# First-stage Fourier weights loaded as float32 by SyncE and cast by VectorE, and unit evictions moved between mask products

### Which function is being tuned?

```python
def hybrid_layer(x, mem, g_norm, w_in, rpb, g_mem, w_mem_kv, w_f_out, w_na_out, w_ca_out, w_out):
    h = rmsnorm(x, g_norm)
    z = h @ w_in                                                       # (B, S, 5888)
    u_f, gate_f, qkv_na, gate_na, q_ca, gate_ca, g_merge = jnp.split(z, cuts, axis=-1)
    y_f = (fourier_mix(u_f) * jax.nn.silu(gate_f)) @ w_f_out          # FFT2 over positions, 4 groups of 96 channels
    o_na = neighborhood_attention(q, k, v, rpb)                        # 6 heads of 64, window 8 x 16
    y_na = (o_na * jax.nn.silu(gate_na)) @ w_na_out
    kv = rmsnorm(mem, g_mem) @ w_mem_kv                                # 256 memory tokens
    o_ca = memory_attention(q_ca, k_mem, v_mem)                        # 4 heads of 64
    y_ca = (o_ca * jax.nn.silu(gate_ca)) @ w_ca_out
    gm = jax.nn.sigmoid(g_merge)
    merged = gm[0] * y_f + gm[1] * y_na + gm[2] * y_ca
    return x + merged @ w_out
# then a final rmsnorm; x_prompt (8, 8192, 1024), x_sample (16, 4096, 1024), all float32
```

### What was edited?

Three things. First, Wf1 is no longer loaded and cast by two transfers of GpSimd's queue: two transfers at the head of SyncE's queue bring it as float32 into a new buffer, and VectorE casts it in eight pieces, two ahead of the loop over k and the rest inside it. In SyncE's queue the constants, x and the source of Wv (before in ScalarE's queue) follow, without the waits for Wf1 and Wv that stood ahead of the later x loads. Second, around the first tile: the scaling of Wv stands behind the first HS copy, u's first product stands ahead of v's, v's waits for the eight pieces of Wv one by one, and ScalarE squares the first two tiles between its Wp evictions, behind a square of one column that has no other use. Third, in the main stage's unit tiles VectorE evicts the unit after the first mask product and not after the second.

```diff
--- before.py
+++ after.py
@@ -250,6 +250,7 @@
         US = ring('us', [o_M + 75712 + 800 * i for i in range(2)], [128, 392], BF16)
         Wv = at('Wv', o_M + 81856, [128, 8, 384], BF16)
         WVS = at('wvs', o_L, [128, 8, 384], F32)
+        WF32 = at('wf32', o_L + 20480, [128, 8, 384], F32)
         GC = ring('gc', [o_M + 58080 + 3136 * i for i in range(2)], [128, 2, 2, 392], BF16)
         YN = ring('yn', [o_M + 64352 + 1568 * i for i in range(2)], [128, 4, 196], BF16)
         YM = ring('ym', [o_M + 67488 + 1568 * i for i in range(2)], [128, 4, 196], BF16)
@@ -306,7 +307,7 @@
 
         s_const, s_f1, s_gnb = sem('const_loaded'), sem('f1_loaded'), sem('gn_gf_loaded')
         s_id, s_wf1, s_wkv, s_win = sem('ident_loaded'), [sem('wf1_loaded%d' % i) for i in range(2)], sem('wkv_loaded'), sem('win_loaded')
-        s_wvs, s_wv = sem('wv_loaded'), sem('wv_scaled')
+        s_wvs, s_wv, s_wfc = sem('wv_loaded'), sem('wv_scaled'), sem('wf1_cast')
         s_rt = [sem('rt_loaded%d' % i) for i in range(2)]
         s_wg = [sem('gate_weights_loaded%d' % i) for i in range(6)]
         s_wb, s_wo = [sem('branch_weights_loaded%d' % i) for i in range(3)], sem('wo_loaded')
@@ -327,11 +328,10 @@
         t_ea, t_ed = sem('t_evicted_act'), sem('t_evicted_dve')
         t_pb = [sem('t_bank_done%d' % i) for i in range(2)]
         k_pe, k_ea, k_ed = sem('kv_done'), sem('kv_evicted_act'), sem('kv_evicted_dve')
-        s_vone = sem('vmt_ones')
         s_kmd = [sem('kmd_stored%d' % i) for i in range(3)]
         s_vmd = [sem('vmd_stored%d' % i) for i in range(3)]
         s_cset = sem('mh_set')
-        s_ones, s_p5 = sem('vs_ones'), sem('p5_zero')
+        s_ones, s_p5 = sem('ones_set'), sem('p5_zero')
         m_xe = sem('xe_loaded')
         m_xp = [sem('xp_loaded%d' % i) for i in range(4)]
         m_tp = sem('hTp_transposed')
@@ -369,8 +369,7 @@
             pe.wait_ge(s_id, 32)
             for k in range(9):
                 if k < 8:
-                    if k % 4 == 0:
-                        pe.wait_ge(s_wf1[k // 4], 16)
+                    pe.wait_ge(s_wfc, k + 1)
                     W(pe, p_te, k - 1)
                     for g in range(4):
                         mm = pe.transpose(out=bkT[6 + k % 2][0:96, g, :], in_=Wf1[:, k, g * 96:(g + 1) * 96], identity=ident)
@@ -392,17 +391,19 @@
         def pe_V(pe, u):
             a = NPJ[u]
             pe.wait_ge(a_ht, u + 1)
-            if a == 0:
-                pe.wait_ge(s_wv, 8)
-                pe.wait_ge(p_we, 16)
             W(pe, a_ve, a)
             for k in range(8):
+                if a == 0:
+                    pe.wait_ge(s_wv, k + 1)
                 mm = pe.matmul(bk[4][:, 0:384], lhsT=HS[u % 2][:, k, :], rhs=Wv[:, k, :], start=(k == 0), stop=(k == 7))
             mm.then_inc(a_v, 1)
 
         def pe_proj(pe, u):
             a = NPJ[u]
             W(pe, a_u, a - 1)
+            if a == 0:
+                pe.wait_ge(a_ht, u + 1)
+                pe.wait_ge(p_we, 16)
             for k in range(8):
                 mm = pe.matmul(bk[2 + a % 2][:, 0:392], lhsT=HS[u % 2][:, k, :], rhs=Wp[:, k, :], start=(k == 0), stop=(k == 7))
             mm.then_inc(a_pj, 1)
@@ -478,13 +479,15 @@
                     pe_T(pe, u + 1)
                 else:
                     pe_Tp(pe, 0)
+                if u == 0:
+                    pe_proj(pe, 0)
                 if not IS_MEM[u]:
                     pe_V(pe, u)
                 if u >= 1 and not IS_MEM[u - 1]:
                     pe_G(pe, u - 1)
                 if u == NTILE - 1:
                     pe_Tp(pe, 1)
-                if not IS_MEM[u]:
+                if u >= 1 and not IS_MEM[u]:
                     pe_proj(pe, u)
                 elif u % 2:
                     pe_kv(pe, MEM_PAIR.index(u // 2))
@@ -594,12 +597,13 @@
                 act.activation(out=KMT[mi % 2][:, hp, :], in_=bk[6 + hp][:, 0:256], func=AF.Copy).then_inc(k_ea, 1)
 
         def act_spectral(act):
-            act.dma_start(out=WVS, in_=w_in[:, 1536:1920].rearrange("(k p) n -> p k n", p=128)).then_inc(s_wvs, 16)
-            act_square(act, 0)
-            act_square(act, 1)
+            act.wait_ge(s_cset, 2)
+            act.activation(out=SSF[0], in_=mh[:, 0:1], func=AF.Square)
             act.wait_ge(s_const, 32)
             for k in range(8):
                 act_wp(act, k)
+                if k in (4, 6):
+                    act_square(act, k // 2 - 2)
             act_square(act, 2)
             act_square(act, 3)
             for u in range(NTILE):
@@ -661,25 +665,34 @@
             for ck in range(2):
                 dve.wait_ge(k_pe, 4 * mi + 2 + ck + 1)
                 if ck == 0:
-                    dve.wait_ge(s_vone, 2)
+                    dve.wait_ge(s_ones, 6)
                     if mi == 2:
                         dve.wait_ge(s_vmd[0], 16)
                 dve.tensor_copy(out=VMT[mi % 2][:, ck, :, 0:64], in_=bk[6 + ck][:, 0:256].rearrange("p (h d) -> p h d", h=4)).then_inc(k_ed, 1)
 
+        def dve_cast(dve, k):
+            if k % 4 == 0:
+                dve.wait_ge(s_wf1[k // 4], 16)
+            dve.tensor_copy(out=Wf1[:, k, :], in_=WF32[:, k, :]).then_inc(s_wfc, 1)
+
         def dve_spectral(dve):
             dve.memset(mh, -0.5).then_inc(s_cset, 1)
             dve.memset(ep, EPS).then_inc(s_cset, 1)
+            for k in range(2):
+                dve_cast(dve, k)
             for k in range(8):
+                if k + 2 < 8:
+                    dve_cast(dve, k + 2)
                 dve.wait_ge(p_t, k + 1)
                 W(dve, p_w, k - 1)
                 dve.tensor_copy(out=WFT[k % 2], in_=bkT[6 + k % 2][0:96, 0:4, :]).then_inc(p_te, 1)
             dve_xb(dve, 0)
             dve_xb(dve, 1)
             dve.wait_ge(s_const, 32)
+            dve_H(dve, 0)
             dve.wait_ge(s_wvs, 16)
             for k in range(8):
                 dve.tensor_scalar(out=Wv[:, k, :], in0=WVS[:, k, :], scalar1=gn_t[:, k:k + 1], scalar2=None, op0=ALU.mult).then_inc(s_wv, 1)
-            dve_H(dve, 0)
             for u in range(NTILE):
                 if u + 1 < NTILE:
                     dve_H(dve, u + 1)
@@ -745,16 +758,13 @@
 
         def pool_spectral(pool):
             pool.dma_start(out=ident, in_=cst['ident'][:, :]).then_inc(s_id, 16)
-            for i in range(2):
-                pool.dma_start(out=Wf1[:, 4 * i:4 * i + 4, :], in_=w_in[512 * i:512 * i + 512, 0:384].rearrange("(k p) n -> p k n", p=128)).then_inc(s_wf1[i], 16)
-                if i == 0:
-                    pool.dma_start(out=cs96, in_=cst['cs96'][:, :]).then_inc(s_id, 16)
+            pool.dma_start(out=cs96, in_=cst['cs96'][:, :]).then_inc(s_id, 16)
             for k in 'ps':
                 pool.dma_start(out=F1[k], in_=cst['f1_' + k][:, :]).then_inc(s_f1, 16)
             for m in VS:
                 pool.memset(m[:, :, :, 64:65], 1.0).then_inc(s_ones, 1)
             for m in VMT:
-                pool.memset(m[:, :, :, 64:65], 1.0).then_inc(s_vone, 1)
+                pool.memset(m[:, :, :, 64:65], 1.0).then_inc(s_ones, 1)
             pool.wait_ge(s_cset, 2)
             for v in range(NPAIR):
                 pool.wait_ge(a_sq, 2 * v + 2)
@@ -812,12 +822,12 @@
                     sp.dma_start(out=g[:, :, s_, :], in_=gd[kind][k0:k0 + 4].rearrange("(k p) c h -> (p c) k h", p=2)).then_inc(s_g, 16)
 
         def sp_spectral(sp):
-            x_load(sp, 0)
+            for i in range(2):
+                sp.dma_start(out=WF32[:, 4 * i:4 * i + 4, :], in_=w_in[512 * i:512 * i + 512, 0:384].rearrange("(k p) n -> p k n", p=128)).then_inc(s_wf1[i], 16)
             sp.dma_start(out=gn_t, in_=gn[:, :]).then_inc(s_const, 16)
             sp.dma_start(out=gmm_t, in_=gmm[:, :]).then_inc(s_const, 16)
-            for i in range(2):
-                sp.wait_ge(s_wf1[i], 16)
-            sp.wait_ge(s_wvs, 16)
+            x_load(sp, 0)
+            sp.dma_start(out=WVS, in_=w_in[:, 1536:1920].rearrange("(k p) n -> p k n", p=128)).then_inc(s_wvs, 16)
             for v in range(1, 4):
                 x_load(sp, v)
             for v in range(NPAIR + 2):
@@ -1275,9 +1285,9 @@
                     dve.wait_ge(m_xl[(i - 1) % 2], 16 * ((i - 1) // 2 + 1))
                     dve.scalar_tensor_tensor(out=xl[:, 0:512], in0=bk[BX], scalar=0.25, in1=xl[:, 0:512], op0=ALU.mult, op1=ALU.add).then_inc(m_r, 1)
                 dve_mask(dve, n, 0)
-                dve_mask(dve, n, 1)
                 if i in MAIN_UNIT:
                     evict_unit2(dve, 'd', MAIN_UNIT[i])
+                dve_mask(dve, n, 1)
                 if 4 <= f + 1 < NT_ALL:
                     dve_eps_x(dve, f + 1)
                 dve_unit(dve, i, 3)
```

### What did one profiled run look like?

One profiled execution on the slowest core, in us unless ns is written; L12 is line 12 of the kernel. 1 busy time (PEld: TensorE's weight loads), 2 busy tenths in 40 slices (PEclk: granted clock), 3 DMA queues, 4 the chain that ended last, 5 costly groups with the idle time before them and its releaser, 6 DMA issues.

```text
span 4012.3 us, 103786 instructions; the slowest of 8 cores (4000.5 to 4012.3 us)
## 1 busy us (share of the span) xinstructions
PE 3904.8 (97%) x34545; PEld 2346.3 (58%) x35056; DVE 2441.9 (61%) x4453; ACT 1930.2 (48%) x3930; POOL 332.7 (8%) x604
## 2 busy tenths in 40 slices
PE   7998999999999999999999999999999999999998
PEld 5665555555555555555555555555555555555554
DVE  4555556666666666666666666666666666665665
ACT  5555544444444444444444444444444444444443
POOL 2221200000000000000000000000000000000000
PEclk9999999999999999999999999999999999999999
DMA  9999963444443543444443443344444434434432
GB/s 239 256 253 286 283 148 99 113 106 105 113 109 93 119 108 99 115 104 106 111 98 86 104 104 93 90 103 98 89 99 103 100 86 103 99 92 94 104 84 66
DMA packets 595005, 487.31 MB, mean 121 GB/s; under 512 B 458624, under 2 KB 528064, under 8 KB 585920
## 3 DMA queue, kind: packets, MB, share of 16 engines
q1 hardware_dynamic: 537872, 363.56, 38.2%
q0 software_dynamic: 32400, 83.46, 7.6%
q10 hardware_dynamic: 24224, 33.63, 2.5%
HBM read 291.90 MB, written 106.37 MB: 99 GB/s over the span
## 4 chain that ended last, share of the span: by engine, by line
PE 90%; DMA 3%; DVE 3%; issue 2%; ACT 2%; SPq 0%; DVEq 0%; ACTq 0%; POOL 0%; POOLq 0%
PE ps L866 42%; PE ps L872 11%; PE ps L929 11%; PE ps L901 10%; PE ps L400 4%; PE ps L407 4%; PE ps L1066 3%; PE ps L911 2%; DVE tr L1206 2%; DMA x<-xs 2%; ACT tr L1092 1%; PE ps L389 1%; PE ps L969 1%; PE ps L469 1%; DMA gd_s<-gs 1%
## 5 line engine op out<-in xcount | busy, mean ns | idle before, releaser
L866 PE MATMUL ps<-Win,hT 128*128 128x384 bf16 (+1 forms) x8831 | 1854.8, 355 | 16.1 <-issue 2.9
L866 PEld LDWEIGHTS ps<-Win,hT 128*128 128x128 bf16 x9216 | 860.6, 98 | 764.0 <-issue 4.1
L1206 DVE SCALAR_TENSOR_TENSOR tr<-tr,ps 128x512 f32<-128x512 f32 x512 | 352.0, 687 | 781.0 <-PE ps L901 673.6
L872 PE MATMUL ps<-hT,Win 128*128 128x128 bf16 x8192 | 519.4, 219 | 2.7 <-ACT Pn L1138 1.3
L872 PEld LDWEIGHTS ps<-hT,Win 128*128 128x128 bf16 x8192 | 480.5, 98 | 62.1 <-issue 3.1
L929 PE MATMUL ps<-Wo,mT 128*128 128x512 bf16 x2032 | 480.0, 379 | 0.0
L1092 ACT ACTIVATE tr<-ps 128x512 f32<-128x512 f32 x512 | 307.0, 600 | 147.1 <-PE ps L866 127.7
L1092 ACT ACTIVATE ta<-ps 128x512 f32<-128x512 f32 x256 | 153.2, 599 | 443.6 <-PE ps L866 288.2
L929 PEld LDWEIGHTS ps<-Wo,mT 128*128 128x128 bf16 x2032 | 198.9, 98 | 239.6
L1138 ACT ACTIVATE Pn<-ps 128x512 bf16<-128x512 f32 x512 | 260.1, 588 | 8.0 <-PE ps L911 8.0
L1206 DVE SCALAR_TENSOR_TENSOR ta<-ta,ps 128x512 f32<-128x512 f32 x256 | 174.7, 682 | 119.1 <-ACT ta L1092 118.8
(11 more groups left out here) (142 smaller groups left out, 4747.8 us busy)
## 6 DMA issues: line engine op xcount, KB each, us to landing
x<-xp SPq DMA_DIRECT2D x32, 1024.0 KB, 9.7
x<-xs SPq DMA_DIRECT2D x32, 1024.0 KB, 15.0
xl<-xp SPq DMA_DIRECT2D x64, 512.0 KB, 3.4
yp<-xl POOLq DMA_DIRECT2D x64, 512.0 KB, 3.6
xe<-xs SPq DMA_DIRECT2D x64, 512.0 KB, 4.2
xl<-xs SPq DMA_DIRECT2D x64, 512.0 KB, 3.7
ys<-xl POOLq DMA_DIRECT2D x63, 512.0 KB, 3.5
xe<-xp SPq DMA_DIRECT2D x60, 512.0 KB, 4.3
```

Source lines behind the costliest of these rows:

```text
L866: mm = pe.matmul(bk[bank][:, 0:n_], lhsT=h[:, k, :], rhs=Win[k][:, col:col + n_], start=(k == 0), stop=(k == 7))
L872: mm = pe.matmul(bk[bank][:, ch * 128:(ch + 1) * 128], lhsT=Win[k][:, col + ch * 128:col + (ch + 1) * 128], rhs=h[:, k, :], start=(k == 0) ...
L1206: dve.scalar_tensor_tensor(out=dst, in0=dst, scalar=1.0, in1=bk[BY], op0=ALU.add, op1=ALU.mult).then_inc(m_m, 1)
```

### How long did it take before?

| what | value |
| --- | --- |
| time, median of 3 executions | 4281.65 us (4015.67 to 4680.94) |
| the profiled execution: its own time, its span | 4013.83 us, 4012.3 us |
| spans of the 8 cores | 4000.5 to 4012.3 us |
| granted TensorE clock, mean of each core | 0.995 to 0.996 |
| busy share of the span: PE, DVE, ACT, POOL | 97%, 61%, 48%, 8% |
| chain that ended last: PE, DMA, DVE, issue, ACT | 90%, 3%, 3%, 2%, 2% |
| DMA rate, first 45 us | 223 GB/s |
| Wf1, a piece (GpSimd's queue, cast in flight), issue to landing | 14.5 us |
| cs96 (GpSimd's queue), issue to landing | 13.6 us |
| float32 source of Wv (ScalarE's queue), 1536 KB, issue to landing | 16.3 us |

### What did the forecast say?

TensorE was taken to carry 90% of the chain that ended last; about 6 us from the start and 6 from the unit tiles took 4013.8 us to 4002, with a range of 3990 to 4285 us.

### What happened to the run time?

The kernel needs nearly the same time, 0.32% less.

| | before | after |
| --- | --- | --- |
| median of 12 executions | 4017.95 us | 4005.69 us |
| lowest | 4015.67 us | 4001.13 us |
| the profiled execution: its time, its span | 4013.83, 4012.3 us | 4006.64, 4005.1 us |
| spans of the 8 cores, mean | 4006.7 us | 3996.7 us |

The ratio after to before is 0.9968, with a 95% interval from 0.9957 to 0.9979: about 12.9 us less, between 8 and 17. Some executions of both kernels have a die at a lower granted clock and take up to 4681 us; the ratio leaves them out.

A forecast was written before the change was run, and what follows sets the result against it.

The forecast's parts named there:

- two gains of 6 us: Kernel start and main stage's unit tiles: about 6 us each, together 12 us off the profiled 4013.8.
- The likeliest time, 4002 us: Whole kernel: 4013.8 us of the profiled execution minus 12, 0.3% less; 0.91 for a change within 2%.
- TensorE's wait in 16 unit tiles: Main stage, ahead of the second scores: 0.4 us idle each, 6.1 in all, removed by moving one mask product behind the evictions.
- The start: Ahead of v's first product: it comes near 23 us instead of 29.02, about 6 us gained.
- The transposes of Wf1: TensorE's first work: starts near 9.5 us instead of 16.84, with Wf1's 1.5 MB landed by 8 to 9 us.
- The weight steps on TensorE: After the transposes begin: eight casts and two squares stretch the steps from 7.7 to some 10 us, ending near 20.
- Taking the scaling of Wv out of the line: VectorE before the first product: scaling runs behind the HS copy, under u's product, minus 2.7 us.
- That the start reaches the end: From first product to kernel end: all of the 6 us gained arrives, as TensorE has no other long wait in this stretch.
- The feared other side: Start: shared queue lands Wv near 20 us or later, casts stretch steps to 1.5 us, no earlier first product; about 4018 us.

### Why was the prediction right?

The prediction said 0.3% less, from two gains of 6 us, one at the start and one in the unit tiles. Measured is 0.32% less (ratio 0.9968, interval 0.9957 to 0.9979). Its two causes are those of the outcome; both sizes were off, in opposite directions, and that they nearly cancel is luck. The range of 3990 to 4285 us was far wider than the change and would have held almost any outcome. The likeliest time, 4002 us, was counted from one execution of 4013.8 us, which lies below all twelve of the comparison (lowest 4015.67); so the median after, 4005.7 us, stands 4 us above the forecast although more was gained than the forecast 12 us.

**The main cause: TensorE's wait in 16 unit tiles.** The prediction read that in 16 tiles of the main stage TensorE idled 0.4 us ahead of its second scores, that VectorE's last unit eviction released it, and that one mask product ahead of the eviction made it late. With only that order changed in the kernel before, the waits were gone from the profile, the stretch from the first to the last unit product fell from 1397.8 to 1390.9 us in the mean (1390.7 to 1391.2 over the cores), and the mean core took 7.5 us less; in the kernel after the stretch is 1390.5. So this part is worth 7 us and not 6.1. The profile's idle time understated it: 0.37 us of idle stood in the row, but the scores start 0.44 us earlier after their unit. The end that the profile gives the matmuls before them is a modelled one; without the wait the scores start at 1919.70 us, 0.07 us ahead of that modelled end at 1919.77. Sixteen times 0.44 is 7.0.

**The start: the first product on x's first tile came earlier by 3.8 us, not 6.** The prediction's own three terms (transposes 7.3 us earlier, weight steps 2.3 us longer, scaling 2.7 us out of the line) add up to 7.7 us and not to the 6 that it gave, with no term for the difference. Measured, they are these.
- The transposes of Wf1 were forecast at 9.5 us, gated by the landing of Wf1. They started at 11.4 on the profiled core, 11.9 in the mean (17.4 before): 5.6 us gained, not 7.3. The first half of Wf1 was there in time, as VectorE's casts began at 6.85 us; the second half landed at 10.9, behind the forecast of 8 to 9, but no cast waited for it. The gate was the cosine table cs96, 18.4 KB in GpSimd's queue, which took 8.8 us from issue to landing beside the large loads and held the first transpose on every core. This is the step that failed: the prediction named both loads as the old wait, but timed the large one alone and gave the small table, still in GpSimd's queue, no time of its own. The identity, ahead of it in that queue, landed at 9.5 us, so by these landings an earlier cs96 alone would have won 1.6 us at most (an estimate).
- The weight steps on TensorE were forecast to stretch from 7.7 to 10 us by the eight casts and the two squares of x, with xb right behind them. TensorE's steps took 8.5 us (11.37 to 19.83). The casts cost nothing: from the first transpose to the end of VectorE's last copy it is 7.1 us before and after. What stretched the line were the two squares, which now stand between ScalarE's evictions of Wp. They did so by another path than the forecast one: VectorE idled 3.71 us until the square of tile 1 and GpSimd's two operations on it were done, since xb needs them. From the first transpose to xb it was 7.0 us and became 10.8, 3.8 us in place of 2.3. This reading rests on the profile's order and releasers; no run moved the squares. They could not simply stand first again, as x, now behind Wf1 in SyncE's queue, landed at 14.9 us, where it had landed at 7.9.
- Taking the scaling of Wv out of the line was forecast to give 2.7 us. With the scaling and v's product put back ahead, the first product came 2.1 us later behind the first transpose: 0.6 us of the 2.7 lies in a stretch in which VectorE waits for TensorE's transpose in any case.

The sum is -5.6 + 3.8 - 2.1, or -3.9 us, and the mean of the cores shows -3.8 (the middle term is of the profiled core).

**That the start reaches the end** was forecast, and held within the noise. With the unit evictions put back and the new start alone the kernel took 0.15% less than before (interval 0.05% to 0.26%). With the first product put off by 18.6 us it took 0.49% more than the kernel after, 19.7 us (13 to 26). The opposite was not absurd: the DMA engines are at 97% from 60 to 250 us in the kernel before.

On the small load the Trainium skill has two sentences that bear, both in "DMA: Bandwidth & Descriptors". "Anatomy of one DMA" gives a fixed cost of about 2.0 us for a transfer of GpSimd and a small part by size; as an estimate by that page, cs96 would land 2.0 us after its issue. The trace has 8.8 us, and the measurement decides. "Issuing engines are not separate DMA queues" says that transfers of all issuing engines run on the same 16 DMA engines and interleave; the trace agrees as far as it goes, as in the first 20 us of the kernel after SyncE's queue took 82.4% of the sixteen engines' time and GpSimd's 7.2%, and only 32 KB stood ahead of cs96 in its own queue. In the kernel before, with a piece of Wf1 ahead of it there, the same 18.4 KB took 13.6 us. That the other loads held it up is inferred from this; no run took them away.

**The feared other side** was that the first product would come no earlier, since x, Wf1 and Wv's source share one queue. The source of Wv landed 15.9 us after its issue at 3.8 us, near 19.7 (up to 22.3 on other cores), and no kernel waited for it, not even the one with the scaling put back ahead, where it began at 24.9 us.

**What stays open.** The single profiles show the slowest core 7.2 us and the mean core 9.9 us earlier, the executions 12.9 us (8 to 17). Between TensorE's product number 91 for v (4.3 us ahead) and the main stage the lead of the start reads 2.6 us; cores of one kernel differ by 11 to 18 us there, so one profile of each can't say whether 1 us is lost. The other way round, with the start alone the mean core took 6.4 us less than in the kernel before on the same chip, give or take 1.7, and the first product explains 3.6 to 3.8 of it. The edit also took away the waits that stood ahead of the later x loads and moved loads between queues; whether that brings something of its own was not tried. Nor was it tried what an earlier cs96 or earlier squares would bring, or what the square of one column is worth: it brought ScalarE's table load of 1.28 us to 1.3 us, where it had stood at 8.0, and ScalarE stood idle behind it for 10 us.

### What carries over to other kernels?

An idle gap that recurs with the same length in the same kind of tile is priced by its count, and can be removed by letting the evictions that TensorE waits for go ahead of work whose reader comes later. Compare the spacing with that of a tile that has no wait: the idle column gave 0.37 us here, the spacing 0.44. At a start, list every operand of the first product's chain, the small tables too, and follow each engine's line in order: an operation put "in between" on one engine (here a square) can become the new last link, while the extra work that one feared (the casts) hides. In this kernel, with TensorE busy for 97% of the span, what the first product gained or lost was found again at the end, within the noise.

### What did the runs show of the hardware?

A transfer of 18.4 KB took 8.8 us from issue to landing at the start of the kernel after, and 13.6 us in the kernel before, while the sixteen DMA engines were loading weights and x. And in the kernel before the eight cores, with equal work, agree within 0.6 us over the 1398 us from the first to the last unit product (within 1.8 us over 1390.5 in the kernel after), but reach the first unit at times from 596.0 to 606.8 us (590.0 to 608.0 after). At v's product number 31 they lie within 2.5 us of each other, at number 91 within 10.1. So the spread of the cores arises in the first stage, where the DMA engines of the kernel before are 97% to 99% busy from 60 to 500 us, and it is as large as the whole gain of this change.
